# Hybrid attention and convolution block on 8 cores: the convolution branch's gated norm kept by phase, POOL's last product as the one that reorders it, three staging buffers

## What was changed

- The product `uc` no longer writes `ucT` in the order of the tokens. It writes `uph`, whose gated products have long been stored to DRAM, and keeps the order by phase, so that all its operands lie in order.
- POOL's product `gcm` reads that by token and writes `ucT`, which gets a place of its own over the third buffer of `ycf`, `ybf` and `ysq`. It walks its operands by token for even channel blocks and by phase for odd ones. It waits for all 16 `uc`.
- The gated products `u` of even channel blocks walk their operands by phase instead of by token: they read PSUM and `th` with a stride and write rows in order. The odd ones are as before.
- `yst` has three buffers instead of two.
- `mergedT`, `sg`, `xres`, `nmr` and `hres` move in SBUF, and with them the waits of `sig` and `mt` of the first merge units: `sig` waits for the last value step, `mt` for all 16 `gcm`.
- `ORDER` changes for all five engines within attention; the lists have the same pieces.

```diff
@@ -73,6 +73,7 @@
 QUARTERS = (3, 2, 0, 1)
 NUR = 3
 NTAPS = 3
+NYST = 3
 SMALL = 96
 ACC = (0, 1, 2)
 FB = 3
@@ -87,25 +88,25 @@
 ORDER = {
...
     "pool": (
-        "xxxxxxxxxxxxxxxxxxxx1xxxxtttttttoQptotQpttoQpttttoxQtpoQpYoYQYpYoQpSYSYSYSYoxQpYYSYSYSSoxxSQSpYSYSYoYQpSSSoSQpcoQpccccoQcpcoQpcoQpxxxccocQcp"
+        "xxxxxxxxxxxxxxxxxxxx1xxxxtttttttoQptotQpttoQtptttoxtQpoQYpYYoYQpYSYSYSoYSQpoxQpSSSSYYxxYYoQYpYYoYSQSpSSSSSoSQpcoQpccccoQcpoQcpcoQpxxxccocQcp"
         "ccccxxxxxxxxxmxxxxmmmmmmmmmrrmmrrmmmmmmrrmmrrmmmmmmmrrGmDmmGDrrGmDmmGmDmrrmDmDmmmrZrZ"    ),
     "sp": (
-        "12UuuuUUUuwuwuwuwyyyyuwuwuwuwyyyyuwuwuwuwuyyyywwwwyyyynxxxxxssxxssxxssxxssxxssxxssxssssss"    ),
+        "12UuuuUUUuwuwuwuwuwyyyyuwuwuwyyyyuwuwuwuwuwyyyywwwyyyynxxxxxssxxssxxssxxssxxssxxssxssssss"    ),
 }
 
 UNIT_BANKS = "45674567456745674567456745674567456745674567333333333333333333333333333333333333333333333334567456"
@@ -399,7 +400,6 @@
     oaT = A.alloc("oaT", [128, 4, T], BF16)
     uph_off = A.p
     uph = A.alloc("uph", [128, 4, NPH, NPOS], BF16)
-    ucT = A.alloc_at("ucT", [128, 4, T], BF16, uph_off)
     ident = A.alloc("ident", [128, 128], BF16)
     identf = A.alloc("identf", [128, 128], F32)
     onesdiv = A.alloc("onesdiv", [128, 128], BF16)
@@ -443,11 +443,14 @@
     ur = [A.alloc_at("ur", [128, 4, 2 + NPOS], BF16, A.p - 1056 * (i + 1)) for i in range(NUR)]
     ur_low = A.p - 1056 * NUR - 3072
     taps.append(A.alloc_at("taps", [128, 4, 3, 128], BF16, ur_low))
-    yst = [A.alloc_at("yst", [128, 4, NPOS], F32, A.p + 2048 * i) for i in range(2)]
+
+    ucT = A.alloc_at("ucT", [128, 4, T], BF16, ycf_off)
+    yst = [A.alloc_at("yst", [128, 4, NPOS], F32, A.p + 2048 * i) for i in range(NYST)]
     mean_sb = A.alloc("mean_sb", [128, 512], F32)
     var_sb = A.alloc("var_sb", [128, 512], F32)
     rstd_c = A.alloc("rstd_c", [128, 512], F32)
     th = [A.alloc("th", [128, 512], F32) for _ in range(NTH)]
+    pt_off = A.p
     pT = [A.alloc("pT", [128, 2, 512], BF16) for _ in range(4)]
     BT8 = A.alloc("BT8", [128, 4, 256], BF16)
     anti = A.alloc("anti", [128, 128], BF16)
@@ -482,13 +485,18 @@
     wout = A.alloc("wout", [128, KC, D], BF16)
     lng_bc = A.alloc("lng", [128, D], F32)
     lnb_bc = A.alloc("lnb", [128, D], F32)
-    mergedT = [A.alloc("mergedT", [128, KC, 512], BF16) for _ in range(2)]
-    sg = [[A.alloc("sg", [128, 512], F32) for _ in range(2)] for _ in range(2)]
-    xres = [A.alloc("xres", [128, D], F32) for _ in range(NXR)]
     junk = [A.alloc("junk", [128, D], BF16) for _ in range(2)]
     bst = [A.alloc("bst", [128, 4], F32) for _ in range(NSL)]
+    assert A.p <= ycf_off
+    mergedT = [A.alloc_at("mergedT", [128, KC, 512], BF16, uph_off + 8 * D * i) for i in range(2)]
+
+    A.p = ycf_off + 16 * D
+    xres = [A.alloc("xres", [128, D], F32) for _ in range(NXR)]
+    A.p = pt_off
+    sg = [[A.alloc("sg", [128, 512], F32) for _ in range(2)] for _ in range(2)]
     nmr = [A.alloc("nmr", [128, 2], F32) for _ in range(NSL)]
     assert A.p <= epi_off
+    A.p = epi_off
     hres = [A.alloc("hres", [128, D], F32) for _ in range(NSL)]
 
     tile_no = {(h, t): n for n, (h, t) in enumerate((h, t) for h in range(4) for t in TORDER)}
@@ -508,10 +516,11 @@
     def th_of(*key):
         return th[plan.th[key]][:, :]
 
-    def quarter_of(cc, i):
-
-        s0 = 4 * QUARTERS[i]
-        return ucT[:, cc, :].rearrange("p (n s) -> p s n", s=NPH)[:, s0:s0 + 4, :]
+    def by_token(x):
+        return x.rearrange("p (n s) -> p n s", s=NPH)
+
+    def by_phase(x):
+        return x.rearrange("p (n s) -> p s n", s=NPH)
 
     def tensor_program(e):
         q = Queue(e, signals)
@@ -816,8 +825,8 @@
                 if before:
                     q.wait_ge("mt", no[before])
                 else:
-                    q.wait_ge("aff", 16)
-                    q.wait_ge("uc", 16)
+
+                    q.wait_ge("pv", len(STEPS))
                 e.activation(out=sg[p][plan.sg[ti, lo, m]][:, 0:w], in_=ps[plan.bank["mg", ti, lo, m][p]][:, 0:w], func=AF.Sigmoid).then_inc(signals["sig"], 1)
             elif kind == "sqr":
                 k, = a
@@ -925,17 +934,20 @@
                 m, t = a
                 q.wait_ge("unit", no["unit", "a", m, t])
 
-                gate("u", uph[:, m, :, 32 * t:32 * t + 32].rearrange("p s n -> p n s"), ("b", m, t), ps[plan.bank["unit", "a", m, t]][:, :], "t_b",
-                     lambda x: x.rearrange("p (n s) -> p n s", s=NPH))
+                rows, key, bank = uph[:, m, :, 32 * t:32 * t + 32], ("b", m, t), ps[plan.bank["unit", "a", m, t]][:, :]
+                if m % 2:
+                    gate("u", rows.rearrange("p s n -> p n s"), key, bank, "t_b", by_token)
+                else:
+                    gate("u", rows, key, bank, "t_b", by_phase)
             elif kind == "gcv":
                 gate("gcv", th_of("gc", *a), ("gc", *a), ps[plan.bank["unit", "gc", *a]][:, :], "t_gc")
             elif kind == "y":
                 k, = a
                 q.wait_ge("conv", k + 1)
                 q.wait_ge("small_in", SMALL)
-                if k >= 2:
-                    q.wait_ge("yst%d" % (k % 2), 16 * (k // 2))
-                e.scalar_tensor_tensor(out=yst[k % 2][:, :, :], in0=ps[FB][:, :].rearrange("p (g n) -> p g n", g=4), scalar=0.5,
+                if k >= NYST:
+                    q.wait_ge("yst%d" % (k % NYST), 16 * (k // NYST))
+                e.scalar_tensor_tensor(out=yst[k % NYST][:, :, :], in0=ps[FB][:, :].rearrange("p (g n) -> p g n", g=4), scalar=0.5,
                                        in1=convb[:, k, :].unsqueeze(2).to_broadcast([128, 4, NPOS]),
                                        op0=ALU.mult, op1=ALU.add).then_inc(signals["y"], 1)
             elif kind == "msq":
@@ -965,9 +977,9 @@
                 t, cc = a
                 q.wait_ge("aff", no["aff", t, cc])
                 q.wait_ge("uscr%d" % cc, 16)
-                e.scalar_tensor_tensor(out=quarter_of(cc, t), in0=th_of("y", t, cc).rearrange("p (s n) -> p s n", s=4), scalar=1.0,
-                                       in1=ycf[t][:, cc, :].rearrange("p (s n) -> p s n", s=4),
-                                       op0=ALU.add, op1=ALU.mult).then_inc(signals["uc"], 1)
+                s0 = 4 * QUARTERS[t]
+                e.scalar_tensor_tensor(out=uph[:, cc, s0:s0 + 4, :].rearrange("p s n -> p (s n)"), in0=th_of("y", t, cc), scalar=1.0,
+                                       in1=ycf[t][:, cc, :], op0=ALU.add, op1=ALU.mult).then_inc(signals["uc"], 1)
             elif kind == "rs":
                 h, t = a
                 n = tile_no[h, t]
@@ -1180,10 +1192,13 @@
                 e.tensor_tensor(out=y, in0=y, in1=rstd_c[:, :], op=ALU.mult).then_inc(signals["scl"], 1)
             elif kind == "gcm":
                 t, cc = a
-                u = ucT[:, cc, cols(t)]
                 q.wait_ge("gcv", no["gcv", t, cc])
-                q.wait_ge("uc", max(no["uc", i, cc] for i in range(4)))
-                e.tensor_tensor(out=u, in0=u, in1=th_of("gc", t, cc), op=ALU.mult).then_inc(signals["gcm"], 1)
+                q.wait_ge("uc", 16)
+                rows, out, g = uph[:, cc, :, 32 * t:32 * t + 32], ucT[:, cc, cols(t)], th_of("gc", t, cc)
+                if cc % 2:
+                    e.tensor_tensor(out=by_phase(out), in0=rows, in1=by_phase(g), op=ALU.mult).then_inc(signals["gcm"], 1)
+                else:
+                    e.tensor_tensor(out=by_token(out), in0=rows.rearrange("p s n -> p n s"), in1=by_token(g), op=ALU.mult).then_inc(signals["gcm"], 1)
             elif kind == "o2p":
                 n = tile_no[tuple(a)]
                 q.wait_ge("rl", n + 1)
@@ -1205,8 +1220,7 @@
                 q.wait_ge("m2", no["m2", ti, lo, m])
                 if ti < 2:
 
-                    q.wait_ge("pv", len(STEPS))
-                    q.wait_ge("uc", no["uc", 3, 3])
+                    q.wait_ge("gcm", 16)
                 else:
                     q.wait_ge("out", 4 * (ti - 1))
                 e.tensor_tensor(out=mergedT[ti % 2][:, m, lo:lo + w], in0=sg[0][s][:, 0:w], in1=sg[1][s][:, 0:w], op=ALU.add).then_inc(signals["mt"], 1)
@@ -1269,11 +1283,11 @@
                 k, = a
                 q.wait_ge("y", k + 1)
                 e.dma_start(out=AP(yscr, 32 * T * k, [[NPOS, 128], [8 * T, 4], [1, NPOS]]),
-                            in_=yst[k % 2][:, :, :]).then_inc(signals["yst%d" % (k % 2)], 16)
+                            in_=yst[k % NYST][:, :, :]).then_inc(signals["yst%d" % (k % NYST)], 16)
             elif kind == "ycf":
                 cc, i = a
-                for p in range(2):
-                    q.wait_ge("yst%d" % p, 32 * (cc + 1))
+                for p in range(NYST):
+                    q.wait_ge("yst%d" % p, 16 * len(range(p, 4 * cc + 4, NYST)))
 
                 q.wait_ge("bt8", 1)
                 q.wait_ge("lamq", 1)
```

(18 more changed lines are left out.)

## The computation

```python
def reference(x, ...):
    proj = h @ w_in                      # (B,S,5632)
    q, k, v, g_attn, glu, g_conv, gates = split(proj)
    # branch A: differential attention, 4 heads, causal, T5 bias
    o = diff_attention(q, k, v, lam, rel_bias)
    o = rms_norm(o, subln_w) * (1.0 - lambda_init)
    y_attn = (o.reshape(B, S, 512) * silu(g_attn)) @ w_attn_proj
    # branch B: Conformer convolution module
    a, bgate = split(glu, 2)
    u = a * sigmoid(bgate)               # the gated product "u" in the kernel
    u = causal_depthwise_conv(u, conv_w, conv_b)   # width 31
    u = layer_norm(u, conv_ln_g, conv_ln_b)        # over the 512 channels
    u = silu(u) * silu(g_conv)           # silu(u) is "uc", the last product "gcm"
    y_conv = u @ w_conv_proj + b_conv_proj
    # merge, output projection, residual, layer norm
    merged = sigmoid(gate_attn) * y_attn + sigmoid(gate_conv) * y_conv
    return layer_norm(alpha * x + merged @ w_out, post_ln_g, post_ln_b)
```

## Where the time went without the edit

| what | value |
|---|---|
| time, median of 2 | 739.03 us (737.17 to 740.89) |
| profiled execution | 740.09 us, span of its slowest core 738.5 us |
| spans of the 8 cores | 726.5 to 738.5 us |
| busy | PE 613.6 us (83%), DVE 343.7 (47%), ACT 306.4 (41%), POOL 225.1 (30%) |
| chain that ended last, by engine | PE 54%, DMA 12%, DVE 10%, issue 10%, POOL 6%, ACT 5% |
| of it, the stores of `yst` | 6% |
| `yst` stores: 16 of 256 KB | median 8.4 us from issue to landing |
| projections and products ahead of attention | 0 to 122 us |
| attention with the convolution branch | 122 to 503 us |
| merge, output projection, last norm | 503 to 738 us |

### One profiled run, no edit

The page is one execution under the profiler, slowest core; times in us unless marked ns, Lnnn a source line. Parts: engine busy times, 40 slices in busy tenths (PEclk is TensorE's granted clock), DMA queues, the critical chain, the costliest instruction groups (busy, mean ns, idle before and its releaser), DMA issues.

```text
span 738.5 us, 11653 instructions; the slowest of 8 cores (726.5 to 738.5 us)
## 1 busy us (share of the span) xinstructions
PE 613.6 (83%) x3962; PEld 320.0 (43%) x3962; DVE 343.7 (47%) x518; ACT 306.4 (41%) x463; POOL 225.1 (30%) x230
## 2 busy tenths in 40 slices
PE   4998998984867895766583887998999999999993
PEld 1343443552544452433241444543444444466771
DVE  0143575151432346759946514344225635633465
ACT  0121112671534787486554556632223323323432
POOL 7000010040320235333514223358221321325852
PEclk9999999996979998798676899999999999999997
DMA  8992681496696200202400000064942302302322
GB/s 113 166 156 24 126 143 58 54 152 153 136 163 145 72 1 1 43 2 39 76 2 1 1 0 2 1 143 89 177 78 87 114 29 87 114 29 87 114 87 86
DMA packets 37966, 58.20 MB, mean 79 GB/s; under 512 B 11247, under 2 KB 24852, under 8 KB 37524
## 3 DMA queue, kind: packets, MB, share of 16 engines
q0 software_dynamic: 11456, 26.22, 24.0%
q1 hardware_dynamic: 26452, 31.23, 13.4%
HBM read 68.97 MB, written 14.69 MB: 113 GB/s over the span
## 4 chain that ended last, share of the span: by engine, by line
PE 54%; DMA 12%; DVE 10%; issue 10%; POOL 6%; ACT 5%; SPq 1%; DVEq 0%; ACTq 0%; POOLq 0%
PE pd L540 38%; PE pd L702 7%; DMA yscr<-yst 6%; PE pd L651 4%; DMA xT<-xt 4%; PE pd L631 3%; DMA bcp<-b_conv_proj 2%; ACT pT L771 1%; PE pd L621 1%; ACT osb L780 1%; DVE od L994 1%; POOL osb L1195 1%; ACT th L744 1%; POOL osb L1191 1%; DVE ycf L963 1%
## 5 line engine op out<-in xcount | busy, mean ns | idle before, releaser
L771 ACT ACTIVATE pT<-pd 128x1024 bf16<-128x1024 f32 (+3 forms) x160 | 138.1, 900 | 73.9 <-PE pd L631 71.9
L540 PE MATMUL pd<-xT,wg 128*128 128x512 bf16 (+1 forms) x640 | 119.0, 340 | 0.0
L540 PE MATMUL pd<-xT,wh 128*128 128x512 bf16 x336 | 92.5, 426 | 27.5 <-DVE yst L938 14.3
L651 PE MATMUL pd<-vaug,pT 128*128 128x130 bf16 x1088 | 95.1, 233 | 7.4 <-ACT osb L780 6.6
L651 PEld LDWEIGHTS pd<-vaug,pT 128*128 128x128 bf16 x1088 | 71.4, 104 | 47.3 <-issue 40.1
L540 PEld LDWEIGHTS pd<-xT,wg 128*128 128x128 bf16 x640 | 63.0, 99 | 50.1 <-issue 2.3
L821 ACT ACTIVATE sg<-pd 128x512 f32<-128x512 f32 (+1 forms) x80 | 39.0, 508 | 85.7 <-PE pd L540 74.7
L1212 POOL TENSOR_TENSOR mergedT<-sg,sg 128x512 bf16<-128x512 f32 (+1 forms) x40 | 45.7, 1147 | 89.5 <-DVE sg L1037 89.5
L744 ACT ACTIVATE th<-pd 128x512 f32<-128x512 f32 x48 | 28.6, 602 | 89.3 <-PE pd L540 83.1
L540 PEld LDWEIGHTS pd<-xT,wh 128*128 128x128 bf16 x336 | 33.7, 107 | 70.2 <-issue 46.0
L540 PE MATMUL pd<-xT,wab 128*128 128x512 bf16 x256 | 57.4, 386 | 3.3 <-DVE vaug L912 3.3
(11 more groups left out here) (119 smaller groups left out, 759.9 us busy)
## 6 DMA issues: line engine op xcount, KB each, us to landing
xres<-x SPq DMA_DIRECT2D x16, 512.0 KB, 3.3
y<-hres SPq DMA_DIRECT2D x14, 512.0 KB, 2.7
taps<-conv_w POOLq DMA_DIRECT2D x16, 384.0 KB, 9.9
yscr<-yst SPq DMA_DIRECT2D x16, 256.0 KB, 8.4
ycf<-yscr SPq DMA_DIRECT2D x16, 256.0 KB, 6.8
wg<-w_gate POOLq DMA_DIRECT2D x8, 512.0 KB, 14.6
wh<-w_head POOLq DMA_DIRECT2D x3, 768.0 KB, 9.8
xT<-xt POOLq DMA_DIRECT2D x8, 256.0 KB, 16.8
```

What stands on the lines that cost most here:

```text
L540: ins = e.matmul(out, left(c), right(c), start=(c == 0), stop=(c == n - 1))
L651: ins = e.matmul(ps[own][:, col:col + 130], pT[i % 4][:, c, (rr - r) * 128:(rr - r + 1) * 128], vaug[:, j, h, :], start=(j == 0 and first) ...
L771: e.activation(out=pT[i % 4][:, :, 0:ncol], in_=src[:, :, 0:ncol], func=AF.Exp, scale=SCALE).then_inc(signals["exp"], 1)
```

## Timing with the edit

Faster: a run takes 5.0% less time than it did.

The changed kernel takes 702.15 us (median of 2, 701.76 to 702.55) against 739.03 us: a ratio of 0.950 (95% interval 0.940 to 0.961), 36.9 us less. The range of the prediction began at 713 us.

The account below looks back on a forecast made before the run. The prediction took attention (122 to 503 us) to have no full engine, with TensorE setting the end but idling for one reason after another. Its sum was 739 - 6 - 10 - 1 + 5 = 727 us, 8 times in 10 between 713 and 740.

Parts of the forecast that it names:

- The order: Lists of all engines in attention: the forecast gave the new order no term in its sum.
- The product `uc`: Gated norm, 290 to 411 us: 0.8 us each instead of 2.469, 27 us of VectorE back, 10 us counted.
- the discount from 27 to 10 us for other chains in that stretch: Gated norm: attention norm and exponentials fill part of the gap, so 10 of VectorE's 27 us count.
- The third buffer: Staging of yst: each store gets one more convolution of slack against VectorE's 23.3 us of waits; 6 us counted.
- The discount for slow stores: Staging of yst: stores are slow themselves, median 8.4 us and 6% of the chain, so 6 us counted.
- The other doubt: From the two-buffer run's expectations, not the forecast: slack behind the last convolution swallows the delay, 702 to 706 us.
- The clock: Attention, 350 to 400 us: TensorE's granted clock given as 0.71, with no time counted for it.
- POOL's longer product: 405 to 515 us: about 2.5 us each, some 21 us of POOL; 4 us lost, 1 more at merge start.
- The gated products by phase: Under a stage TensorE fills: eight of 2.434 us become 1 to 2.5 us each, gaining 1 us at most.
- The strongest way to the other side: POOL's strided products take 4 us or more, delaying attention norms and merge: 748 us; slower by over 2% 0.06.

## Afterwards

### Why the prediction went the right way and fell short

The prediction was 727 us, faster by 12; the kernel takes 702.15 us, faster by 36.9. Its direction and its place (attention, not the merge) were right. Its sum left out the order of the lists and had two terms that were too small, the product `uc` and the third buffer.

Main cause. In attention TensorE stood idle for 97.6 us on the slowest core, 78.5 of them behind VectorE, and three parts of the change each take from that. A third buffer for `yst` alone makes the kernel 10.7 us faster (740.88 to 730.23 us): VectorE no longer waits for stores with PSUM bank 3 held meanwhile. The norm kept by phase, with its shorter product, takes another 18.9 us in the old order (730.23 to 711.32 us), and it takes them between the ends of tiles 8 and 12 (124 against 101 us). There the kernel before has its worst stretch: from 290 to 411 us VectorE was busy 87.5 of 121 us and TensorE got only 517 matmuls done, at a granted clock of 0.75; with the whole change it does 736 there, at 0.93. The new order alone makes the kernel 17.2 us faster (739.55 to 722.35 us). The last two overlap: with the third buffer in, both together are worth 28 us (730.2 to 702.2), not 36. With the whole change TensorE's idle time in attention is 70.4 us, 54.2 of them behind VectorE.

- **The order, counted as nothing: the term that was missing.** The prediction never priced it. The kernel before with the new order alone took 722.35 us, 17.2 us faster; with everything else already in, the order still gave 9.2 us (711.32 to 702.15 us). A list of pieces of the same number and kind was read as neutral, while the trace before held waits of TensorE for pieces of VectorE that are not late by their inputs, but by their place in the list: one of 7.9 us, up to 367.4 us, for a bank whose matmuls had ended 9 us before VectorE came to it. By itself the order shortened attention by 17.3 us on the slowest core: 9.0 us less waiting for VectorE, 4.8 less for ScalarE, and 4.4 us of faster matmuls, less 0.9 us more for transfers. With everything else already in, it took 5.6 us of waits for ScalarE and 3.7 us of slow matmuls away, and none for VectorE (52.0 before it, 54.2 with it). So its effect is shown and its way only in part.
- **The product `uc`: mechanism right, price too small.** Predicted were 0.8 us for each, 27 us of VectorE's time back, and 10 us of the kernel's; measured 0.714 us and 28.1 us. With the old lists and three buffers, keeping the norm by phase was worth 18.9 us net of what POOL lost (730.23 to 711.32 us), with the new lists 10.4 us net (712.56 to 702.15 us). A likely reason for the difference is that both shorten the same waits, as the one of 7.9 us, which two products `uc` and a place in the list make up together. With POOL's 4 to 6 us added back, the gross price in the new order is 14 to 16 us, and the prediction's 10 was too low for either. The term that failed is the discount from 27 to 10 us for other chains in that stretch. That these (norm, exponentials, bank turns) also pass through VectorE or TensorE and get faster with them is argued; no run tests it.
- **The third buffer: mechanism right, half the size.** Predicted 6 us; with three staging buffers and nothing else the kernel took 10.7 us less, and with two in the changed kernel 12.2 us more. The discount for slow stores (8.4 us in the median) was wrong: with three buffers VectorE's 23.3 us of waits for them went to zero. The other doubt, that slack behind it would swallow the delay, fell too: with two buffers in the changed kernel the last copy comes 13 us later and the merge starts 12.6 us later.
- **The clock, named but not in the sum.** TensorE's busy time fell from 613.6 to 601.0 us for the same 3962 matmuls. These 12.6 us are a third of the gain of the profiled span (38.3 us); by the means of the cores it is 9.4 of 34.8 us. In 300 to 411 us of the kernel before there are chains of eight 512-column matmuls of 3.57 and 3.42 us beside the 1.73 us that the same chain takes elsewhere: half the rate, so the lower of its two levels (1.2 against 2.4 GHz), in a stretch where TensorE had stood idle for 34% of the time (79.4 of 121 us busy). The Trainium skill says in "TensorE: Matmul & The Clock Gate", Part 1, that the clock passes at one of two rates, set by how busy the engine has been; the trace agrees with it: 3.57 against 1.73 us for the same chain, and a granted clock in 290 to 411 us of 0.75 with TensorE idle 34% of the time and of 0.93, after the change, with it idle 22%. Filling TensorE's gaps was thus paid twice here, and the sum paid once.
- **POOL's longer product: the size right, in part by luck.** Predicted was a loss of 5 us in all for 21 us more of POOL. POOL took only 12.2 us more, and with the product in order again, the reordering left out, the kernel was still 4 to 6 us faster. The place fits: 3.6 us lie between the last tile and the merge, where the last attention norm shares POOL with these products, and 0.5 us behind the start of the merge.
- **The gated products by phase: as far as seen, right.** At 1.01 us for eight of them instead of 2.43, VectorE gets 11.3 us back under a stage that TensorE fills; the last of the 16 starts at 121.2 instead of 121.9 us. They were not run alone, so their price in the kernel's time, predicted as 1 us at most, is not shown.
- **The strongest way to the other side did not come.** It needed POOL's products at 4 us or more; they take 1.5 and 2.4 us. Its 748 us don't follow from its own terms either: 16 products of 3 us more are 48 us, against 17 us of predicted gains.

What stays open is which of the moves in the lists help, why they shorten the waits for ScalarE, and how the 12.6 us of clock divide among the parts. TensorE's busy time on the profiled cores was 607.7 us with the third buffer alone, 604.1 with the order alone, 604.9 with all but the order, and 601.0 both with everything and with everything but the norm kept by phase; these parts overlap too.

### What to carry to other kernels

Where the engines run fixed lists, price the lists too: a wait of TensorE for a bank that another engine could have emptied earlier is a gain that a new order can have with no work removed (17.2 us here). It can overlap with what shortening the work would give, so the two are not added up: here the three parts taken singly make 46.8 us (10.7, 18.9 and 17.2), and together 36.9. When a list of waits gets shorter in one window, look at the whole stage too, since waits move out of the window and to other engines. The 13 us of delay in the staging reached the merge whole; discount such a delay only for slack that the trace shows. When an engine's gaps close in a stretch of low granted clock, count the faster matmuls as well.

### What the runs showed of the hardware

In the forms timed here, on VectorE, the side of the stride mattered more than its length. With its inputs in order, 512 columns written as bf16 in steps of 32 bytes (the old `uc`) took 2.34 us in the median, and in steps of 256 bytes (the old `u`) 2.43 us. Reading both operands as f32 in steps of 64 bytes, one of them from PSUM, and writing in order took only 1.01 us; with everything in order it is 0.69 us. On POOL, reading bf16 in steps of 256 bytes and writing in order took 1.52 us, reading one f32 operand in steps of 64 bytes and writing in steps of 32 bytes 2.41 us, and all in order 1.16 us, so there the two sides can't be told apart. Four products `u` in the stage ahead of attention of the kernel after:

```profile
103.94 1.02 DVE L864 SCALAR_TENSOR_TENSOR uph<-th,pd 128x512 bf16<-128x512 f32 x1 [2.45 <-PE pd L549]
107.39 1.01 DVE L864 SCALAR_TENSOR_TENSOR uph<-th,pd 128x512 bf16<-128x512 f32 x1 [2.44 <-PE pd L549]
110.84 2.44 DVE L864 SCALAR_TENSOR_TENSOR uph<-th,pd 128x512 bf16<-128x512 f32 x1 [2.44 <-PE pd L549]
114.30 2.43 DVE L864 SCALAR_TENSOR_TENSOR uph<-th,pd 128x512 bf16<-128x512 f32 x1 [1.02 <-PE pd L549]
```

The columns are the start, the duration, and the idle time ahead with what ended it; the first two are by phase and the last two by token. The Trainium skill says in "SBUF — State Buffer", under Door 1, that SBUF has lines of 16 bytes and that each access that crosses to a new one pays, by which steps of 32 to 256 bytes in SBUF would cost on both sides. The trace agrees that both cost, and shows that on VectorE the write in steps of 32 bytes cost five times as much as the reads in steps of 64 bytes (1.65 us over the ordered form against 0.32). One of the two operands read lies in PSUM, so the 0.32 us are not SBUF's alone.
